# Opening of a fused encoder layer: waits per bank, an earlier high part, sums taken out in two operations, one norm's row loaded later

**Trace summary.** The page is one execution under the profiler, slowest core; times in us unless marked ns, Lnnn a source line. Parts: engine busy times, 40 slices in busy tenths (PEclk is TensorE's granted clock), DMA queues, the critical chain, the costliest instruction groups (busy, mean ns, idle before and its releaser), DMA issues.

```text
span 560.7 us, 6895 instructions
## 1 busy us (share of the span) xinstructions
PE 521.0 (93%) x2418; PEld 405.8 (72%) x2419; DVE 448.7 (80%) x465; ACT 303.3 (54%) x376; POOL 138.0 (25%) x89
## 2 busy tenths in 40 slices
PE   1689999999989998878999999999999999999984
PEld 0168888877868875447888888888888888888741
DVE  1148996966955348798999999999999999999747
ACT  3147404134051036327877787777877778777513
POOL 0019972177432007250210111001110111000050
PEclk9999999999999999989999999999999999999998
DMA  8999828749953233139999999999999999991084
GB/s 329 410 395 413 311 76 312 300 180 391 421 197 145 85 102 123 76 119 338 340 397 410 399 411 409 427 409 405 414 408 427 410 421 399 427 384 60 37 315 174
DMA packets 35450, 171.11 MB, mean 305 GB/s; under 512 B 4362, under 2 KB 5458, under 8 KB 20068
## 3 DMA queue, kind: packets, MB, share of 16 engines
q1 hardware_dynamic: 27840, 151.04, 68.3%
q0 software_dynamic: 4032, 14.68, 6.9%
q10 hardware_dynamic: 3556, 5.09, 2.6%
HBM read 158.73 MB, written 12.08 MB: 305 GB/s over the span
## 4 chain that ended last, share of the span: by engine, by line
PE 82%; DVE 8%; DMA 5%; ACT 1%; SPq 1%; issue 1%; POOL 1%; DVEq 0%; POOLq 0%
PE bank L1327 24%; PE bank L1329 24%; PE bank L1328 24%; DMA ring<-in_w_ada 4%; PE bank L1474 2%; PE bank L1322 2%; DVE ring_lo L1041 2%; DVE h_tok L934 2%; DMA y_back<-y_dram,row_of 1%; PE bank L1500 1%; PE bank L1290 1%; PE bank L1373 1%; DVE out_sb L1229 1%; PE bank L1267 1%; POOL y_back L549 1%
## 5 line engine op out<-in xcount | busy, mean ns | idle before, releaser
L584 ACT ACTIVATE w_hi<-ring 128x1024 fp32r<-128x1024 f32 x220 | 218.7, 1059 | 41.3 <-DVE hT_lo L908 13.9
L1041 DVE TENSOR_TENSOR ring_lo<-ring,w_hi 128x2048 fp32r<-128x2048 f32 x96 | 215.5, 2287 | 10.7 <-ACT w_hi L584 10.6
L1327 PE MATMUL bank<-w_hi,xT_hi 128*128 128x512 f32 x256 | 101.5, 396 | 3.0 <-DVE xT_lo L1050 2.6
L476 POOL TENSOR_TENSOR ring_lo<-ring,w_hi 128x1024 fp32r<-128x1024 f32 x28 | 80.3, 2896 | 87.9 <-ACT w_hi L584 87.9
L1329 PE MATMUL bank<-ring_lo,xT_hi 128*128 128x512 f32 x256 | 100.0, 391 | 0.0
L1328 PE MATMUL bank<-w_hi,xT_lo 128*128 128x512 f32 x256 | 99.7, 390 | 0.0
L481 POOL COPY tok_now<-tok_of 128x1 int32 (+1 forms) x16 | 14.7, 924 | 191.7 <-PE bank L1474 178.7
L1327 PEld LDWEIGHTS bank<-w_hi,xT_hi 128*128 128x128 f32 x256 | 48.3, 189 | 13.2 <-DVE xT_lo L1050 2.9
L1329 PEld LDWEIGHTS bank<-ring_lo,xT_hi 128*128 128x128 f32 x256 | 48.1, 188 | 10.3
L1328 PEld LDWEIGHTS bank<-w_hi,xT_lo 128*128 128x128 f32 x256 | 48.2, 188 | 9.4
L1327 PE MATMUL bank<-w_hi,hT_hi 128*128 128x512 f32 x128 | 50.2, 392 | 2.2 <-DVE hT_lo L896 2.1
(11 more groups left out here) (224 smaller groups left out, 677.8 us busy)
## 6 DMA issues: line engine op xcount, KB each, us to landing
ring<-in_exp_w_gate SPq DMA_DIRECT2D x32, 1024.0 KB, 8.4
ring<-in_exp_w_up SPq DMA_DIRECT2D x32, 1024.0 KB, 7.7
ring<-in_exp_w_down SPq DMA_DIRECT2D x32, 1024.0 KB, 8.7
ring<-in_w_ada SPq DMA_DIRECT2D x24, 1024.0 KB, 14.7
ring<-in_w_in SPq DMA_DIRECT2D x10, 1024.0 KB, 18.1
y_dram<-y_rows SPq DMA_DIRECT2D x15, 512.0 KB, 9.4
ring<-in_w_out SPq DMA_DIRECT2D x4, 1024.0 KB, 8.5
xs<-in_x ACTq DMA_DIRECT2D x4, 512.0 KB, 7.2
```

The source lines that it names most:

```text
L476: nc.gpsimd.tensor_tensor(low_of_piece(p), raw_of(p), w_hi[:, p % SLOTS, :].bitcast(F32), ALU.subtract).then_inc(lo_pool, 1)
L584: nc.scalar.activation(w_hi[:, p % SLOTS, :], raw_of(p), ACT.Copy).then_inc(hi_ready, 1)
L1041: v.tensor_tensor(ring_lo[u][:], ring[:, u, :], w_hi[:, p % SLOTS:p % SLOTS + 2, :].bitcast(F32) .rearrange("p a n -> p (a n)"), ALU.subtr ...
L1327: mm(out_ap, a_hi, b_hi, start=first, stop=False)
```

**Timings so far.**

| | before |
|---|---|
| median of 3 runs (lowest to highest) | 566.82 us (566.43 to 568.28) |
| profiled execution, its time / its span | 562.47 us / 560.7 us |
| PE / PEld / DVE / ACT / POOL busy | 521.0 / 405.8 / 448.7 / 303.3 / 138.0 us |
| granted TensorE clock, mean | 0.993 |
| chain of work that ended last: PE / DVE / DMA | 82% / 8% / 5% |
| PE busy from 42 to 70, 70 to 100, 100 to 130 us | 28.00, 30.00, 30.00 us |
| DMA share in the same stretches | 0.92, 0.56, 0.65 |
| DVE's add unit that fills the second ADA third, last one begins | 126.03 us, 4.79 us for two |
| PE's sum over it (L1277) | 133.99 us |

**Computes.**

```python
ada = c_act @ w_ada[l] + b_ada[l]
sh1, sc1, g1, sh2, sc2, g2 = jnp.split(ada, N_ADA, axis=-1)
h = modulate(rms_norm(x, norm1_g[l]), sh1, sc1)
proj = h @ w_in[l]
b_gate, c_gate, hc, u, v = jnp.split(proj, split_pts, axis=-1)
y_conv = short_gated_conv(b_gate, c_gate, hc, conv_w[l], conv_b[l])
y_sp = spatial_gating(jax.nn.gelu(u), jax.nn.gelu(v), sp_norm_g[l], sp_w[l], sp_b[l])
...
x = x + g1[:, None, :] * (y @ w_out[l])
h2 = modulate(rms_norm(x, norm2_g[l]), sh2, sc2)
x = x + g2[:, None, :] * moe(h2, router_w, router_b, exp_w_gate[l], exp_w_up[l], exp_w_down[l])
return rms_norm(x, final_g)
```

**Modification.** The memset of `ada0` and its two waits go. The first third is formed with 32 equal weight columns instead of one, so each sum stands on 32 partitions, and it is copied out in one operation on each of two engines (64 partitions each) instead of two one-partition operations each. ACT writes the high part of weight piece 0 before the modulation, and the others one place earlier; the load of `spg_b` is issued after the modulation instead of behind the tokens. Chunk 0's first quarter waits for the first two slices, then for slice b before it writes bank b, instead of for four slices; the three unread matmuls and their wait go.

```diff
--- before.py
+++ after.py
@@ -468,8 +468,6 @@
             nc.gpsimd.affine_select(out=ident[:], in_=ident[:], compare_op=ALU.not_equal, fill=1.0,
                                     base=0, pattern=[[-1, P]], channel_multiplier=1).then_inc(consts, 1)
 
-            nc.gpsimd.memset(ada0[:], 0.0).then_inc(s_zeroed, 1)
-
             def low(p, ready):
 
                 pool.wait_ge(hi_ready, ready)
@@ -563,8 +561,6 @@
             act_e.dma_start(w_s[:], sp_w[0].rearrange("h i j -> i h j")).then_inc(ws_in, 16)
             for t in range(T):
                 act_e.dma_start(xs[:, t, :], x[0, t * P:(t + 1) * P, :]).then_inc(x_in[t], 16)
-            act_e.dma_start(spg_b[:], sp_norm_g.broadcast_to([P, DS])).then_inc(spg_in, 16)
-
             act_e.wait_ge(s_vcols, 1)
             nc.scalar.activation(vcols[:, 0:K], vcols[:, 0:K], ACT.Silu).then_inc(s_silu_c, 1)
 
@@ -587,10 +583,8 @@
                 high(p, chunk_unit(p) if p < FIRST_MOE_PIECE else moe_unit(p))
 
             act_e.wait_ge(ada_used, 8)
-            act_e.wait_ge(s_zeroed, 1)
-            for j in (2, 3):
-                r = slice(32 * j, 32 * j + 1)
-                nc.scalar.activation(ada0[r, :], bank[r, 7, :], ACT.Copy).then_inc(s_ada_row, 1)
+            nc.scalar.activation(ada0[64:P, :], bank[64:P, 7, :], ACT.Copy).then_inc(s_ada_row, 1)
+            high1(0)
 
             act_e.wait_ge(s_mod1, 2)
             for k in range(K):
@@ -600,9 +594,10 @@
                 if k % 2:
                     act_e.wait_ge(s_modded, k + 1)
                     nc.scalar.activation(hT_hi[:, k, :], bank[:, k, :], ACT.Copy).then_inc(s_hThi, 1)
-                    high1(k // 2)
-
-            for p in range(4, 8):
+                    high1(k // 2 + 1)
+
+            act_e.dma_start(spg_b[:], sp_norm_g.broadcast_to([P, DS])).then_inc(spg_in, 16)
+            for p in range(5, 8):
                 high1(p)
             for t in range(T):
                 wait_bank(act_e, 0, t)
@@ -623,7 +618,7 @@
                 nc.scalar.activation(z[:, t, :], bank[:, t, :], ACT.Copy).then_inc(s_c, 1)
 
             act_e.wait_ge(s_mixed, 4)
-            act_e.wait_ge(s_zeroed, 3)
+            act_e.wait_ge(s_zeroed, 2)
             bias_rows(ada1, 1)
             bias_rows(ada2, 2)
             for j in range(2):
@@ -789,10 +784,7 @@
                 v.tensor_scalar(diag1[:, t, :], ident[:], r1[:, t:t + 1], None, ALU.mult).then_inc(s_diag1, 1)
 
             dve.wait_ge(ada_used, 8)
-            dve.wait_ge(s_zeroed, 1)
-            for j in range(2):
-                r = slice(32 * j, 32 * j + 1)
-                v.tensor_copy(ada0[r, :], bank[r, 7, :]).then_inc(s_ada_row, 1)
+            v.tensor_copy(ada0[0:64, :], bank[0:64, 7, :]).then_inc(s_ada_row, 1)
 
             dve.wait_ge(s_vcols, 2)
             dve.wait_ge(s_cols, 1)
@@ -1264,7 +1256,8 @@
                     u = ada_units[0][k]
                     pe.wait_ge(landed[u % RING], 16 * (u // RING + 1))
                     for j in range(4):
-                        m = mm(bank[32 * j:32 * j + 1, b, :], vcols[:, k:k + 1], ring[:, u % RING, j * BANK:(j + 1) * BANK],
+
+                        m = mm(bank[32 * j:32 * j + 32, b, :], vcols[:, k:k + 1].broadcast_to([P, 32]), ring[:, u % RING, j * BANK:(j + 1) * BANK],
                                start=(k == 0), stop=(k == K - 1))
                     m.then_inc(ada_used, 1)
                     between(k)
@@ -1307,7 +1300,7 @@
             pe.wait_ge(s_silu_c, 1)
             ada(7, in_ada0)
             pe.wait_ge(s_wsT_sb, 2)
-            pe.wait_ge(s_ada_row, 4)
+            pe.wait_ge(s_ada_row, 2)
             turn_ada(ada0, 4).then_inc(s_cols, 1)
             for k in (5, 6, 7, 4):
                 if k == 4:
@@ -1336,10 +1329,13 @@
 
                 for q in range(4):
                     p = 4 * n + q
-                    if n == 0:
-                        pe.wait_ge(s_hT, max(2 * q + 2, 4))
+                    if n == 0 and q != 1:
+                        pe.wait_ge(s_hT, 2 * q + 2)
                     pe.wait_ge(lo_pool, p + 1)
                     for b in range(4):
+                        if n == 0 and q == 0 and b > 1:
+
+                            pe.wait_ge(s_hT, b + 1)
                         if q == 0 and b > 1 and before_last_banks:
                             before_last_banks(b)
                         tile = slice(b * P, (b + 1) * P)
@@ -1358,8 +1354,6 @@
                     if between:
                         between(q)
 
-            pe.wait_ge(s_hT, 1)
-            keep_clock_up(0, 3)
             chunk(0, 0, True)
             pe.wait_ge(s_hT, K)
             chunk(1, 4, True)
```

**After the run.** The kernel now needs 0.69% less time.

| | before | after |
|---|---|---|
| median of 20 runs (lowest to highest) | 566.44 us (563.57 to 571.01) | 562.09 us (558.53 to 567.90) |
| ratio, 95% interval | | 0.9931 (0.9905 to 0.9957) |
| profiled execution, its time / its span | 562.47 / 560.7 us | 561.09 / 559.3 us |
| granted TensorE clock, mean of it | 0.993 | 0.988 |

The kernel is 0.69% faster by the ratio, 3.9 us of 566.44; the two medians differ by 4.35 us. The prediction was 563.2 us. First the opening after the change: timeline, start us, duration us, engine, line, operation, tiles.

What follows compares the result with a forecast made beforehand. From the first product at 41.97 us PE was taken as the bound, with a serial chain ahead. 2.7 + 0.7 + 0.4 = 3.8 us, perhaps 0.2 us lost, gave 563.2 us, range 561.8 to 565.2.

Steps and rivals of the forecast that it cites:

- the gates: Ahead of PE's first product: lifting four slices, unread matmuls and piece 0's late low part gains about 2.7 us.
- the copies: Copying out the sums ahead of the modulation: two copies of 1.39 us become one, 0.7 us less.
- the row load: Opening loads: holding back 0.26 MB of traffic ahead of the unit PE awaits at 26.53 us gains perhaps 0.4 us.
- a piece that comes late: Opening, weight pieces: perhaps 0.2 us of the gain lost to one arriving late.
- The waits per bank: Chunk 0's first quarter: banks 0 and 1 give PE about the work slices three and four need; cost nothing.
- The wide weight columns: Forming the first third with 32 equal weight columns instead of one should cost nothing.
- The earlier high part fits between the copies and the modulation: ACT, before the modulation: piece 0's high part fits there, so its low part should be there in time.
- That the gain passes to the end: After the opening: PE has no gap up to 130 us and later slot loads move with the products; 3.8 us.
- A DMA share of 1.01 among the experts: Expert stage, PE busy 220.00 of 220 us: the way by which the gain could shrink; no size given.
- The clock as the way to a slower kernel: First two quarters: a short wait halves PE speed over 48 matmuls, costs about 11 us, ends near 574; slower 0.03.
- The rival that the gain is chance of the clock: Routing stage, posed with the order-alone run: granted clock makes the gain, no steady gain in timed rounds; no chance given.

**Why the prediction was right, and which step of it failed.**

The main cause of the measured 3.9 us (ratio 0.9931, 0.9905 to 0.9957) is that PE's first product no longer stands behind three gates: before, piece 0's low part ended at 41.67 us, three matmuls whose result nothing reads at 41.86, and the fourth slice was split at 41.91, and the product began at 41.97. With the new order alone (waits per bank, early high part, no unread matmuls) in the kernel before, the product started at 39.05 us instead of 41.97, and the kernel took 562.34 us against 566.19, ratio 0.9931 (0.9903 to 0.9958). The whole change brings the start to 37.89 us. The time of each step in the two traces, in us:

| step | before | after | earlier by |
|---|---|---|---|
| sums complete, copies start | 33.54 | 32.56 | 0.98 |
| copies over | 34.93 | 33.24 | 1.69 |
| modulation's columns ready | 36.20 | 34.51 | 1.69 |
| modulation starts | 36.23 | 35.04 | 1.19 |
| second slice split | 39.03 | 37.84 | 1.19 |
| first product | 41.97 | 37.89 | 4.08 |

The prediction added 2.7 us for the gates, 0.7 for the copies and 0.4 for the row load, less perhaps 0.2 for a piece that comes late. The lead of 4.08 us is 2.89 + 0.71 + 0.98 - 0.50. That the sum came so near is in part luck: the row load brought 0.58 us more than said and the early high part cost 0.30 more, and these two errors cancelled in part.

- **The gates, predicted 2.7 us, measured 2.89.** Between the modulation's start and the first product there were 5.74 us before and 2.85 after. The prediction named the four slices, the low part of piece 0 and the unread matmuls as what held the start, and counted on the change to lift all three. Each put back alone in the changed kernel showed it: the wait for four slices gave 5.74 us again, the late high part 5.57, the unread matmuls 4.54. For the last, the record of the first product overlaps theirs; by the second product they cost 1.99 us.
- **The waits per bank, predicted to cost nothing**, did so: from 37.89 us on the products follow each other without a break, and PE is busy 28.00 of 28 us from 42 to 70 us.
- **One copy for two, predicted 0.7 us, measured 0.71**, 0.68 us against 1.39. The wide weight columns, predicted to cost nothing, made a unit's products 1.06 us instead of 1.04; with the row load back in its old place the sums were complete at 33.56 us, against 33.54 before.
- **The row load, predicted 0.4 us, measured 1.0.** This term was mis-sized: 0.26 MB would be 0.6 us even by the bytes, at 420 GB/s. Put back alone the load moved the sums from 32.56 to 33.56 us. Between the traces before and after, its queue's share of the 16 DMA engines fell by 0.99 us, for 0.26 MB in 144 packets. The error lay on the good side.
- **"The earlier high part fits between the copies and the modulation", with 0.2 us perhaps lost: this step failed.** The high part needs a unit for which ACT waited until 33.95 us, ahead of the modulation, which so began 0.53 us after its columns were ready, against 0.03 before. With the high part put back behind the first slices the modulation again began 0.03 us behind its columns. With the unread matmuls put back instead, where the sums came 0.3 us earlier, it began 1.13 us behind them. I had costed the operation and not what it waits for.
- **A second reason why it hardly fits was overlooked.** If the unit is there in time, the low part on POOL starts together with DVE's last small multiply for the columns, and that takes 2.36 us instead of 0.17. With the sums delayed by two more matmuls this came about as then expected, and the first product came at 41.14 us; with the row load put back it turned 1 us of later sums into 2.69 us of later product. The wait for the unit hid this in the traced execution of the changed kernel; which of the two its other 19 executions met is not shown.
- **That the gain passes to the end** held where the clock let it: the lead was 4.08 us at the start and still 4.08 at 200 us, and with the order alone changed 2.92 us became a span 2.8 us shorter. A DMA share of 1.01 among the experts, named as the way by which the gain could shrink, took next to nothing: the lead was 1.62 us behind the first products of the first expert and 1.58 behind the last expert.
- **The clock as the way to a slower kernel** did not occur in chunk 0: in the changed kernel PE is granted 1.00 there. With the high part of piece 0 put back PE was granted 1.00 behind 2.51 us without work. That the clock can fall at this place one execution shows, whose clock had been at 0.83 from 20 to 30 us already: with the wait for four slices put back and the long multiply beside it, PE idled 4.56 us, was then granted 0.50, and lost about 2.6 us. In the section on activity and the clock ("What's actually happening") of the page "TensorE: Matmul & The Clock Gate" the Trainium skill says that the array is throttled by default and that activity releases it; that run agrees, with 0.50 behind the idle stretch and 1.00 from 50 to 70 us.

The rival that the gain is chance of the clock falls. The clock differs from execution to execution, 0.978 to 0.993 in 20 executions of the changed kernel and 0.981 to 0.991 in 17 of the kernel before, and moves the time by several us; in the traced execution of the changed kernel it took most of the 2.7 us by which the lead of 4.08 shrank. But the average of these clocks is 0.986 for the changed kernel and 0.987 for the one before, and at the same mean clock of 0.988 the three executions of before had 566.38 to 566.69 us and the three of after 561.09 to 563.01. That the change itself makes the later dips more or less frequent is not shown.

**What to carry to other kernels.**

Before one gate of an engine's start is lifted, list all that end near it; here three ended within 0.3 us, and any one of them left in place kept about 2 to 2.9 us of the 2.9. An operation put earlier into an in-order engine brings its own waits with it, so ask when its input lands, and what its result then sets off on other engines beside the critical chain. Cost a small load that is spread over the partitions by the DMA share that it takes, not by its bytes: here it was about 0.9 to 1 us against 0.6.

**What was not expected of the hardware.**

**A small DVE operation waits for a whole POOL operation.** The 128x8 multiply, both operands in SBUF, took 0.17 us alone and 2.35 to 2.36 us in all three runs in which a POOL tensor_tensor of 2.35 us had begun 0.01 to 0.02 us ahead of it. DVE's subtraction with one operand in a PSUM bank took the same 1.29 us for two beside a running POOL operation (36.55 us after the change, POOL from 35.09 to 37.45). In the section "SBUF: two separate sides" of its page "SBUF — State Buffer" the Trainium skill describes the port pair that both engines share as an exclusive lock: whoever starts first holds it for the whole instruction, and a DVE operation with two SBUF inputs takes part against a GpSimd operation that reads SBUF. These runs agree for the case in which POOL starts first, and a lead of 0.01 us was enough for a wait of 2.2; no run here has the two overlap the other way round.

**A one-row load spread to 128 partitions**, 2 KB each, took more of the DMA engines than its 0.26 MB. By the shares before and after the change it cost 0.99 us of all 16 engines, an estimate that makes 265 GB/s; by the averages of all eight traces it is 0.90 us and 290 GB/s. From 10 to 30 us all queues together moved 400 to 426 GB/s in the two traces.
